# Four turned chunks ahead of the first product, units reordered, and the last 256 output columns in two groups of 128

**Profiler page.** One profiled execution on the slowest core, in us unless ns is written; L12 is line 12 of the kernel. 1 busy time (PEld: TensorE's weight loads), 2 busy tenths in 40 slices (PEclk: granted clock), 3 DMA queues, 4 the chain that ended last, 5 costly groups with the idle time before them and its releaser, 6 DMA issues.

```text
span 134.1 us, 2034 instructions; the slowest of 8 cores (131.3 to 134.1 us)
## 1 busy us (share of the span) xinstructions
PE 116.2 (87%) x698; PEld 80.1 (60%) x698; DVE 109.0 (81%) x259; ACT 89.0 (66%) x168; POOL 15.9 (12%) x27
## 2 busy tenths in 40 slices
PE   2800379999999999999999999999999979999980
PEld 1100157788888888888857655666665647662650
DVE  4819769989997994779997998639998999998391
ACT  4069934745575356699457959999654789999500
POOL 6500000000000000790000000001970000000000
PEclk9999999999999999999999999999999999999999
DMA  2998999999999999999999978108999999995003
GB/s 35 176 328 249 328 304 366 332 302 323 325 325 335 340 338 333 320 291 325 349 357 325 337 293 313 42 5 288 279 284 315 315 323 334 260 367 220 0 0 78
DMA packets 7707, 36.06 MB, mean 269 GB/s; under 512 B 1041, under 2 KB 1425, under 8 KB 5394
## 3 DMA queue, kind: packets, MB, share of 16 engines
q1 hardware_dynamic: 7538, 35.81, 82.6%
q10 hardware_dynamic: 160, 0.13, 0.4%
HBM read 35.68 MB, written 0.26 MB: 268 GB/s over the span
## 4 chain that ended last, share of the span: by engine, by line
PE 66%; DMA 10%; DVE 9%; ACT 8%; SPq 3%; issue 2%; DVEq 0%; ACTq 0%
PE ps L966 26%; DMA ada_w<-ada 10%; PE ps L992 6%; PE ps L1000 6%; PE ps L993 5%; PE ps L1047 5%; PE ps L1014 3%; PE ps L1023 3%; PE ps L1034 3%; PE ps L1148 3%; DVE sc_sb L830 2%; ACT sc_sb L489 2%; ACT pt L495 2%; DVE lru_h L782 2%; PE ps L951 2%
## 5 line engine op out<-in xcount | busy, mean ns | idle before, releaser
L966 PE MATMUL ps<-h_hl,a_hi 128*128 128x512 f32 x96 | 24.7, 407 | 0.7 <-ACT h_hl L382 0.7
L966 PEld LDWEIGHTS ps<-h_hl,a_hi 128*128 128x128 f32 x96 | 18.7, 196 | 5.1 <-ACT h_hl L382 1.1
L646 DVE CUSTOM_DVE_ANT_0 ada_w<-ada_w,c_b,cols_sb 128x1024 f32<-128x1024 f32 x16 | 20.5, 1279 | 1.3 <-DMA ada_w<-ada 1.3
L951 PE MATMUL ps<-ident,xt 128*128 128x128 f32 x32 | 6.6, 333 | 10.0 <-DVE xt L638 8.1
L374 ACT ACTIVATE a_hi<-a_raw 128x768 fp32r<-128x768 f32 x7 | 5.9, 846 | 13.5 <-DMA a_raw<-w_a 13.5
L966 PE MATMUL ps<-h_hl,a_lo 128*128 128x512 f32 x48 | 13.7, 423 | 0.0
L992 PE MATMUL ps<-kv_hi,h_hl 128*128 128x512 f32 x32 | 12.7, 397 | 0.0
L951 PEld LDWEIGHTS ps<-ident,xt 128*128 128x128 f32 x32 | 4.8, 167 | 13.1 <-issue 9.3
L993 PE MATMUL ps<-kv_hi,h_hl 128*128 128x512 f32 x32 | 12.5, 390 | 0.0
L326 POOL TENSOR_SCALAR bias<-bias 64x512 f32<-64x512 f32 x2 | 5.0, 2486 | 48.7 <-DVE h_hl L665 48.6
L966 PEld LDWEIGHTS ps<-h_hl,a_lo 128*128 128x128 f32 x48 | 9.5, 206 | 1.9
(11 more groups left out here) (219 smaller groups left out, 240.5 us busy)
## 6 DMA issues: line engine op xcount, KB each, us to landing
ada_w<-ada SPq DMA_DIRECT2D x16, 512.0 KB, 14.9
w<-w SPq DMA_DIRECT2D x2, 2048.0 KB, 32.1
out_w<-w_o SPq DMA_DIRECT2D x4, 1024.0 KB, 21.8
a_raw<-w_a SPq DMA_DIRECT2D x8, 384.0 KB, 16.1
gate_r<-gate_rows SPq DMA_DIRECT2D x3, 1024.0 KB, 17.4
q_w<-w_q SPq DMA_DIRECT2D x2, 1072.0 KB, 26.0
xt<-x_rows SPq DMA_DIRECT2D x4, 512.0 KB, 8.0
kv_raw<-w_kv SPq DMA_DIRECT2D x2, 1024.0 KB, 20.2
```

The costliest lines, as they stand in the source:

```text
L646: v.tensor_tensor_reduce(out=r[:, part], in0=r[:, part], in1=c_b[:], scale=0.5, scalar=b_col[:, part, k:k + 1], op0=ALU.mult, op1=ALU.add, ...
L951: last = flip(dst[:, t * P:(t + 1) * P], xt[:, t, k * P:(k + 1) * P], ident[:])
L966: return mm(dst, w[k % A_HL][:, m * P:(m + 1) * P], h[:, k, :], start=start, stop=stop)
```

**Old kernel.**

| | before |
|---|---|
| time, median of 2 runs | 134.32 us (133.9 to 134.73) |
| the profiled execution | 135.89 us, span of its slowest core 134.1 us (the cores: 131.3 to 134.1) |
| busy share: PE, DVE, ACT | 87%, 81%, 66% |
| chain that ended last, shares | PE 66%, DMA 10%, DVE 9%, ACT 8% |
| `PEclk`, 40 slices | 9 in every slice |
| chain, 4.56 to 17.65 us | DMA ada_w<-ada, 13.09 us |
| chain, 28.82 to 32.94 us | PE ps L966 x18, 4.12 us |
| chain, 101.22 to 109.19 us | DVE |
| chain, 109.19 to 118.72 us | ACT |
| chain, 118.77 to 126.6 us | PE, with c_pt on ACT at 124.73 |
| chain, 126.66 us to the end of computation | DVE |

**Computes.**

```python
mod = silu(c) @ w_ada + b_ada
shift, scale, gate = split(mod, 3)
h = rms_norm(x, norm_g) * (1 + scale) + shift        # 512 x 1024
proj = h @ w_in                                      # x_lru, z_lru, q, k_cmp, v_cmp, k_slc, v_slc, k_win, v_win, gates, z_nsa
h_lru = rg_lru(causal_depthwise_conv(x_lru, conv_w, conv_b), ...)
y_lru = rms_norm(h_lru, g_out_lru) * silu(z_lru)
o_nsa = g0 * o_cmp + g1 * o_slc + g2 * o_win         # attention of 64 own rows on compressed, selected, windowed keys
y_nsa = rms_norm(o_nsa, g_out_nsa) * silu(z_nsa)
out = x + gate * (concat([y_lru, y_nsa]) @ w_out)    # 64 x 1024 on each core
```

**Change tried.** Six things change together. Start: chunks 0 to 3 are turned tile by tile as x becomes ready, ACT scales the last two tiles of x in halves, and two turned chunks are copied to SBUF. Chunk 0's products are put in another order. Turns left in the loop are those of chunks 4 to 7. The high part of chunk 7's weights is made on DVE. Small column operations of DVE stand earlier. The scan of the fourth recurrence tile stands behind the units' factors, and PE's and ACT's pieces around units 6 and 7 and the gate diagonals are reordered. The last 256 columns of each half are computed in two groups of 128 with a signal each; both stores keep their size.

```diff
...
-    B_X, B_CMP, B_T, B_T2, B_C = (0, 1, 2, 3), (4, 5), (6, 7), 5, (4, 5)
+    B_X, B_CMP, B_T, B_C = (0, 1, 2, 3), (4, 5), (6, 7, 4, 5), (4, 5)
     B_KV, B_RG, B_Q = (6, 7, 0, 1), (2, 3), 4
...
     B_CS = (0, 1)
-    B_SS, B_OUTL, B_OUTN, B_GATE = 1, 5, (0, 4), 7
+    B_SS, B_OUTL, B_OUTN, B_GATE = 1, 5, (0, 4, 2), 7
...
         sp.wait_ge(c_mm, 1)
-        sp.wait_ge(h_ready, 3)
         for n in range(2):
...
         for n in range(2):
-            sp.wait_ge(res_ready, n + 1)
+            sp.wait_ge(res_ready, 2 * n + 1)
             sp.dma_start(out[:, n * 256:n * 256 + 256], res[0:OWN, n * 256:n * 256 + 256]).then_inc(stored, 16)
...
-        def x_scale(t):
+        def x_scale(t, half):
             act.wait_ge(recips, t + 1)
-            sc.activation(xt[:, t, :], xt[:, t, :], ACT.Copy, scale=rs_x[:, t:t + 1]).then_inc(x_ready, 1)
+            part = slice(half * 512, half * 512 + 512)
+            sc.activation(xt[:, t, part], xt[:, t, part], ACT.Copy, scale=rs_x[:, t:t + 1]).then_inc(x_ready, 1)
...
             act.wait_ge(mod_step, 2 * k + 2)
-            src = x_t2[:] if k == 2 else bank(B_T[k % 2])
+            if k in (2, 3):
+                act.wait_ge(x_t_ready, k - 1)
+            src = x_t[:, k - 2] if k in (2, 3) else bank(B_T[k % 2])
             sc.activation(h_hi[:, k, :], src, ACT.Identity, bias=mod[:, k, 0:1], scale=s1[:, k:k + 1]).then_inc(h_hi_ready, 1)
...
                 act.wait_ge(h_lo_ready, k - H_RING + 1)
-            if k == 2:
-                act.wait_ge(x_t2_ready, 1)
             sc.activation(h_f[k % H_RING][:], src, ACT.Identity, bias=mod[:, k, 0:1], scale=s1[:, k:k + 1]).then_inc(h_ready, 1)
             if k == 0:
-                act.wait_ge(turned, 3)
-                sc.activation(x_t2[:], bank(B_T2), ACT.Copy).then_inc(x_t2_ready, 1)
+                for j in range(2):
+                    act.wait_ge(turned, 3 + j)
+                    sc.activation(x_t[:, j], bank(B_T[2 + j]), ACT.Copy).then_inc(x_t_ready, 1)
             act.wait_ge(h_ready, k + 1)
...
-        x_scale(2)
-        x_scale(3)
+        for half in range(2):
+            x_scale(2, half)
+            x_scale(3, half)
         h_parts(0)
         for k in range(1, KC):
-            a_high(k)
+            if k < KC - 1:
+                a_high(k)
             h_parts(k)
...
-        diagonals(0)
         pt_copy(6)
         pt_copy(7)
+        diagonals(0)
         sc.activation(root[:, 3:4], eps[:], ACT.Exp)
...
         diagonals(1)
+        diagonals(2)
         act.wait_ge(ct_mm, 1)
         sc.activation(c_pt[:].rearrange("p k n -> p (k n)"), ps[0:CW, B_CB, :], ACT.Copy).then_inc(cpt_ready, 1)
-        diagonals(2)
         act.wait_ge(l_ss, 1)
...
         for n in range(2):
-            act.wait_ge(res_ready, n + 1)
+            act.wait_ge(res_ready, 2 * n + 1)
             act.dma_start(out[:, 512 + n * 256:512 + n * 256 + 256], res[OWN:P, n * 256:n * 256 + 256]).then_inc(stored, 16)
...
         v.tensor_scalar(valid[:], own_slot[:], first_sb, 2.0 * STRIDE - 1, ALU.subtract, ALU.is_ge).then_inc(masks_ready, 1)
+        for m, r in enumerate((R_BA, R_BX)):
+            v.tensor_scalar(hb[:, m, :], cols_a[:, :, r], 0.5, None, ALU.mult).then_inc(cols_ready, 1)
+        v.tensor_scalar(gl_half[:], cols_a[:, :, R_GL], 0.5, None, ALU.mult).then_inc(cols_ready, 1)
+        v.tensor_scalar(gn_half[:], cols_a[:, :, R_GN], 0.5, None, ALU.mult).then_inc(cols_ready, 1)
+        for b, r in enumerate((Q_GS, Q_GW, Q_GC)):
+            v.scalar_tensor_tensor(out=gk[:, b:b + 1], in0=cols_b[:, Q_GQ:Q_GQ + 1], scalar=SCALE * (0.5 if b == 2 else 1.0),
+                                   in1=cols_b[:, r:r + 1], op0=ALU.mult, op1=ALU.mult).then_inc(cols_ready, 1)
...
         def a_low(k):
-            dve.wait_ge(a_hi_ready if k else a_hi_first, k if k else 2)
+            if k in (0, KC - 1):
+                dve.wait_ge(a_hi_first, 4 if k else 2)
+            else:
+                dve.wait_ge(a_hi_ready, k)
             dve.wait_ge(a_in[k % A_RAW], 16 * (k // A_RAW + 1))
...
         link(v.tensor_tensor(bias_c[:], bias_c[:], slot_c[:], ALU.add))
-        for t in range(T):
+        for t in range(T - 1):
             normalise(t)
         modulate(0, 1)
+        normalise(T - 1)
         scale_column(0)
         modulate(0, 0)
-        dve.wait_ge(a_in[0], 16)
-        for half in range(2):
-            part = slice(half * WA // 2, (half + 1) * WA // 2)
-            v.tensor_copy(a_hi[0][:, part], a_raw[0][:, part]).then_inc(a_hi_first, 1)
+
+        def a_high(k):
+            dve.wait_ge(a_in[k % A_RAW], 16 * (k // A_RAW + 1))
+            if k:
+                dve.wait_ge(a_done, k - A_HL + 1)
+            for half in range(2):
+                part = slice(half * WA // 2, (half + 1) * WA // 2)
+                v.tensor_copy(a_hi[k % A_HL][:, part], a_raw[k % A_RAW][:, part]).then_inc(a_hi_first, 1)
+
+        a_high(0)
         for k in range(KC):
+            if k == KC - 1:
+                a_high(k)
             a_low(k)
...
                 v.tensor_scalar(c_silu[:], c_silu[:], 0.5, None, ALU.mult).then_inc(c_ready, 1)
-        for m, r in enumerate((R_BA, R_BX)):
-            v.tensor_scalar(hb[:, m, :], cols_a[:, :, r], 0.5, None, ALU.mult).then_inc(cols_ready, 1)
-        v.tensor_scalar(gl_half[:], cols_a[:, :, R_GL], 0.5, None, ALU.mult).then_inc(cols_ready, 1)
-        v.tensor_scalar(gn_half[:], cols_a[:, :, R_GN], 0.5, None, ALU.mult).then_inc(cols_ready, 1)
-        for b, r in enumerate((Q_GS, Q_GW, Q_GC)):
-            v.scalar_tensor_tensor(out=gk[:, b:b + 1], in0=cols_b[:, Q_GQ:Q_GQ + 1], scalar=SCALE * (0.5 if b == 2 else 1.0),
-                                   in1=cols_b[:, r:r + 1], op0=ALU.mult, op1=ALU.mult).then_inc(cols_ready, 1)
         link(v.memset(lru_x[:, :, 0:3], 0.0))
...
         v.scalar_tensor_tensor(out=gl_q[:], in0=gl_q[:], scalar=1.0, in1=bank(B_HID)[:, 0:HID], op0=ALU.add, op1=ALU.mult).then_inc(gl_poly, 1)
-        lru_scan(3)
         factor(2)
...
             v.tensor_tensor(zn, zn, gain[:].unsqueeze(2).broadcast_to([P, CT, OWN]), ALU.mult).then_inc(z_ready, 1)
+        lru_scan(3)
         dve.wait_ge(z_ready, 2)
...
         dve.wait_ge(base_ready, 1)
-        for n in range(2):
-            half = slice(n * 256, n * 256 + 256)
+        for n, (first, count) in enumerate(((0, 256), (256, 128), (384, 128))):
+            part = slice(first, first + count)
             dve.wait_ge(nsa_mm, n + 1)
-            link(v.scalar_tensor_tensor(out=res[:, half], in0=bank(B_OUTN[n])[:, 0:256], scalar=rs_y[:, 1:2], in1=g_bc[:, half], op0=ALU.mult, op1=ALU.mult))
-            v.tensor_tensor(res[:, half], res[:, half], base[:, half], ALU.add).then_inc(res_ready, 1)
+            link(v.scalar_tensor_tensor(out=res[:, part], in0=bank(B_OUTN[n])[:, 0:count], scalar=rs_y[:, 1:2], in1=g_bc[:, part],
+                                        op0=ALU.mult, op1=ALU.mult))
+            v.tensor_tensor(res[:, part], res[:, part], base[:, part], ALU.add).then_inc(res_ready, 1)
...
-        def turn_x(k):
-
-            dst = bank(B_T2 if k == 2 else B_T[k % 2])
+        def turn_x(k, t):
+            return flip(bank(B_T[k if k < 4 else k % 2])[:, t * P:(t + 1) * P], xt[:, t, k * P:(k + 1) * P], ident[:])
+
+        def turn_late(k):
+
+            pe.wait_ge(x_ready, 6)
+            pe.wait_ge(h_ready, k - 3 if k < 6 else k - 1)
             for t in range(T):
-                if k == 0:
-                    pe.wait_ge(x_ready, t + 1)
-                last = flip(dst[:, t * P:(t + 1) * P], xt[:, t, k * P:(k + 1) * P], ident[:])
+                last = turn_x(k, t)
             last.then_inc(turned, 1)
...
         pe.wait_ge(ident_ready, 1)
-        turn_x(0)
-        turn_x(1)
         pe.wait_ge(cb_step, 2)
-        turn_x(2)
+        for t in range(T):
+            pe.wait_ge(x_ready, t + 1)
+            for k in range(4):
+                last = turn_x(k, t)
+                if t == T - 1:
+                    last.then_inc(turned, 1)
+        def product(k, m, w, h, start=False, stop=False):
+            dst = bank(B_X[m] if m < CT else B_CMP[m - CT])
+            return mm(dst, w[k % A_HL][:, m * P:(m + 1) * P], h[:, k, :], start=start, stop=stop)
+
+        def first_chunk():
+
+            pe.wait_ge(h_hi_ready, 1)
+            for m in range(CT):
+                if m % (WM // 2) == 0:
+                    pe.wait_ge(a_hi_first, 1 + m // (WM // 2))
+                product(0, m, a_hi, h_hi, start=True)
+            pe.wait_ge(a_lo_ready, 1)
+            for m in range(CT):
+                product(0, m, a_lo, h_hi)
+            for m in range(CT, WM):
+                pe.wait_ge(x_t_ready, 1 + m - CT)
+                product(0, m, a_hi, h_hi, start=True)
+                product(0, m, a_lo, h_hi)
+
         for k in range(KC):
-            pe.wait_ge(h_hi_ready, k + 1)
-            pe.wait_ge(a_hi_ready if k else a_hi_first, max(k, 1))
-
```

(44 more changed lines are left out.)

**Effect.** About level: a run takes 0.43% more time than it did.

The changed kernel takes 135.18 us (median of 36 runs, 134.32 to 136.3), the kernel before 134.68 us (35 runs) beside it. The ratio is 1.0043, 95% interval 1.0026 to 1.0061, so it is slower by 0.6 us (0.0043 x 134.7), 0.35 to 0.8. The forecast was a gain of 0.3 us. In some runs a die shows a lower granted clock and the time is some per cent longer; ratios and spans here leave such runs out.

What follows compares the result with a forecast made beforehand. Limits were taken as modulation weights at the start, PE until the scores, a nearly full DVE in the units and DVE in the tail. 134.32 - 0.44 - 0.15 + 0.35 = 134.1 us; predicted 134.0, range 132.5 to 135.2.

Steps and rivals of the forecast that it cites:

- -0.44 us at the start: Loop of products up to the scores, paced by PE: five turns become four, one costs 0.44 us, so -0.4.
- -0.15 in the stage of the units: Units' stage: beyond cancelling gain and loss, 0.1 to 0.2 us less because the gate sum then waits no more.
- +0.35 in the tail: Tail, limited by DVE: four operations on 128 columns, about 0.3 each, replace two on 256 of some 0.42; +0.35 us.
- turning earlier starts nothing earlier: Start: the first product, at 20.44 us, waits for modulation weights, not turned x, so turning tile by tile gains nothing there.
- 0.33 us for each early product: First products after the start: 0.33 us each before the change, against 0.23 later (4.12 for 18).
- the way to a loss: Start: PE's early idle time slows the first products by another dozen, giving 135.3 us.
- gain and loss cancel: Units' stage: 0.6 to 0.7 us earlier and two diagonals of 0.68 off the path, offset by later gate row and c_pt; 0.0.
- way to 132.6 us: Units' stage: DVE keeps up, so 0.65 and 0.6 us both reach the end, and turned chunks save ACT waits.

**Why the prediction was wrong.**

The forecast summed three stages: -0.44 us at the start (a turn less on TensorE), -0.15 in the stage of the units, +0.35 in the tail, 134.1 us in all, given as 134.0. The kernel became slower by 0.6 us, ratio 1.0043. The time, 135.18 us, fell just inside the range up to 135.2; the direction was wrong. The step that failed is the sum of the tail, which priced VectorE's four operations and put TensorE's split at nothing: it cost 0.4 us more, outside the spans of the cores. And the two gains, 0.44 and 0.15 us, did not reach the time.

**The main cause is the split of the last 256 columns.** The changed kernel without it takes 1.0000 of the time before (0.9972 to 1.0028), and the split alone in the kernel before costs 1.0072 (1.0040 to 1.0104). It costs in two places.

**DVE in the tail: right in mechanism and size.** Four operations on 128 columns for two on 256 were put at 0.35 us. DVE's last stretch went from 1.80 to 2.12 us on all eight cores. An operation on 128 columns still takes 0.29 to 0.35 us where 256 take 0.42 to 0.48, so halving the columns doesn't halve the time: twice 0.29 for 0.42 is 0.16 us more. And DVE, not the product, was what the stores waited for: TensorE had finished all columns at 128.76 us, and DVE came to the first 128 of them at 128.83.

**What the tail's term left out: TensorE's 16 products more.** They delay nothing that DVE waits for, and the forecast gave them no price. But with their 16 weight loads they make TensorE's program longer, and some cores then read a sixth block of 16 KB of instructions, after 128 us or even after the last instruction of the span: five of eight cores in the changed kernel's profile, none of eight before. The time of a run exceeded the longest span of its cores by 1.74 to 1.86 us in every run of every kernel with 698 or 702 products, and by up to 3.03 us, mean 2.21, in the changed kernel with its 714. With only TensorE's last group made whole again, and DVE still in pieces, this excess was 1.79 us in the mean, and the ratio 1.0019. That it goes with TensorE's additional products is shown by taking them out and by adding them alone to the kernel before (excess up to 2.80 us). That the read of the block is the wait itself is only argued, from the packets' times. Where it came during the last store (128.6 and 129.4 us), that core's span ended 3.3 us after DVE instead of 2.6 to 2.8. Where it came after the span, no record shows who waited: the profiled executions with such a read at 133.2 to 133.8 us exceeded their longest span by 1.8 and 1.9 us, the one with a read at 134.2 us by 2.8. Why some cores and runs have it and others don't stays open. The Trainium skill, "Runtime: NRT & Kernel Launch", section "Instruction fetch mechanics", says that engines refill their instructions in blocks of 16 KiB, 256 instructions, at a cost that is mostly hidden. The trace agrees with the size (five packets, 0.08 MB). If the block is the cause, its cost was not hidden here, at the end of the program: 0.4 us in the mean.

**The start: the turn was worth what was said, and the slowest core didn't get it.** The forecast took 0.44 us off for one turn less between the products. From the 25th product of the chunks to the first product of keys and values the shortest time of any core went from 29.23 to 28.76 us, 0.47 for the turn taken out. The first product also comes about 0.3 us sooner after the first turn (5.63 us instead of 5.95, means over the profiled cores of four kernels with the new start and five with the old), so the forecast's statement that turning earlier starts nothing earlier was wrong in a small way. Against that the stretch from the first product to the 25th became longer, 7.75 us instead of 7.32 in the same means. The new order finishes its turns early and then leaves TensorE idle ahead of the first product, for 0.78 us on most cores and 0.6 to 2.2 us in all, where before seven of eight cores had no such gap. The granted clock reads 1.00 in the windows there, yet the first products start 0.43 us apart, which for 512 columns is the lower of the two levels of the clock (1.2 GHz), and only later 0.23 apart, near the higher one (2.4 GHz). The Trainium skill, "TensorE: Matmul & The Clock Gate", section "Wait — 56ns, not 53.3ns?", gives 426.7 ns at 512 columns for the lower level, and the trace agrees (0.43 us). The forecast's 0.33 us for each early product is a mean over products 0.43 and 0.23 apart, so one slow product costs 0.20 us and not 0.10. How many products run slowly differs from core to core (6 to 10 on six cores of the changed kernel's profile, none on the other two), and with the start alone the mean span fell by 0.22 us and the longest not at all, 132.35 us against 132.30. That the idle time matters is shown by one more kernel, the same start with four more turns in that gap: its ratio was 0.9951 where the start alone had 1.0013, and the stretch to the 25th product 7.18 us where that had 7.80. The forecast had named this as the way to a loss; it should have been a term that cancels the gain.

**The units: gain and loss cancel as forecast, the 0.15 us for the gate sum did not come.** The forecast said that the scan moved behind the factors and the diagonals moved behind the copies gain 0.65 and 0.6 us, and that the last gate row, 0.5 us later, and its diagonals, now ahead of c_pt, take it back. The stretch from the first score product to the product with c_pt is 25.17 us and was 25.15, and the last gate row starts 0.42 us later in it. The gain is seen as idle time: TensorE now waits 1.05 us for c_pt and waited 0.09. From the product with c_pt to DVE's operation on the gate sum it is 1.28 us and was 1.29, so no wait was saved there; with the units reordered alone the ratio is 0.9997. The forecast's way to 132.6 us, both gains reaching the end, adds up to 132.8; no row had shown the rest, which it put down to waits of ACT.

The terms as measured: start 0.0 on the slowest core, units 0.0, DVE's tail +0.3, the time beyond the spans +0.4. Their sum of 0.7 us lies within the measured 0.35 to 0.8.

**What to carry to other kernels.**

Splitting the last group so that a consumer can begin sooner pays only if that consumer waits; look at what releases its first operation, and if it is its own previous one, the split is two more fixed costs. Count the time of a run beyond its longest span as a stage of its own: a change that only lengthens a program can cost there, and no chain of waits of one core shows it. On eight cores a gain that differs from core to core counts for its worst core; an engine that finishes its preparation early and then stands still before the main products may lose as much as it gained.

**What the runs showed of the hardware.**

A sixth instruction block is read only by kernels with 714 products on TensorE, on 5 of 8, 1 of 8 and 1 of 8 profiled cores of the three such kernels, never with 698 or 702, and with 714 the run's time beyond the longest span spreads from a band of 0.12 us to one of 1.3 us. And four turns of 128 columns, whose result nobody uses, made the kernel with the new start faster by 0.6 %: the products behind them came sooner to 0.23 us each.
